# Reading the moving columns of layer 0's gate, up and down projections in blocks taken in turn from both halves

**Profiler page.** How to read it: one execution, slowest core, us unless ns; L and a number is a source line. 1 busy time by engine, 2 the same in 40 slices (tenths; PEclk the granted TensorE clock), 3 DMA queues, 4 the chain that set the end, 5 groups by cost and what they waited for, 6 DMA issues and landing times.

```text
span 2805.7 us, 37210 instructions
## 1 busy us (share of the span) xinstructions
PE 2764.0 (99%) x13558; PEld 2293.6 (82%) x13558; DVE 1580.2 (56%) x1947; ACT 1411.3 (50%) x2003; POOL 111.8 (4%) x79
## 2 busy tenths in 40 slices
PE   9999999999999999999999999999999999999998
PEld 7878888888888888887878787887888888888886
DVE  5544665545544444459696968654555445454444
ACT  5444545444444444457777677644444444444343
POOL 0000000000000000002212121000000000000000
PEclk9999999999999999999999999999999999999999
DMA  7564466666666666565454545555666666666664
GB/s 256 150 194 149 153 194 184 192 187 188 191 189 188 187 190 190 182 184 178 149 177 154 174 154 181 179 174 173 188 190 190 189 188 193 187 187 189 207 191 148
DMA packets 263891, 511.11 MB, mean 182 GB/s; under 512 B 20417, under 2 KB 20673, under 8 KB 263505
## 3 DMA queue, kind: packets, MB, share of 16 engines
q1 hardware_dynamic: 259792, 494.67, 58.4%
q0 software_dynamic: 3152, 11.57, 1.3%
q10 hardware_dynamic: 816, 3.15, 0.3%
HBM read 504.04 MB, written 5.28 MB: 182 GB/s over the span
## 4 chain that ended last, share of the span: by engine, by line
PE 91%; DVE 5%; DVEq 2%; ACT 1%; issue 1%; DMA 1%; SPq 0%; ACTq 0%
PE acc L580 28%; PE acc L586 28%; PE acc L581 28%; PE aux L807 2%; PE aux L633 2%; DVE wlo L1473 2%; DVE arena L1866 1%; DVEq L1870 1%; PE aux L801 1%; PE aux L813 1%; DVE const L1866 1%; DVE arena L1904 1%; DMA wraw<-in_l_w_in 0%; PE aux L793 0%; DVE arena L1901 0%
## 5 line engine op out<-in xcount | busy, mean ns | idle before, releaser
L1473 DVE TENSOR_TENSOR wlo<-wraw,whi 128x1024 fp32r<-128x1024 f32 x928 | 1160.1, 1259 | 1012.3 <-ACT whi L1002 1004.5
L1002 ACT ACTIVATE whi<-wraw 128x1024 fp32r<-128x1024 f32 x928 | 978.4, 1059 | 1163.7 <-PE acc L586 1086.1
L580 PE MATMUL acc<-whi,hT_hi 128*128 128x512 f32 x2624 | 1038.9, 396 | 0.9 <-ACT arena L1012 0.5
L581 PE MATMUL acc<-whi,hT_lo 128*128 128x512 f32 x2624 | 1025.6, 391 | 0.0
L586 PE MATMUL acc<-wlo,hT_hi 128*128 128x512 f32 x2624 | 704.5, 390 | 9.3 <-DVE wlo L1473 9.2
L586 PEld LDWEIGHTS acc<-wlo,hT_hi 128*128 128x128 f32 x2624 | 491.5, 188 | 118.2 <-DVE wlo L1473 16.1
L580 PEld LDWEIGHTS acc<-whi,hT_hi 128*128 128x128 f32 x2624 | 495.5, 189 | 102.9 <-ACT whi L1002 0.9
L581 PEld LDWEIGHTS acc<-whi,hT_lo 128*128 128x128 f32 x2624 | 495.2, 189 | 100.1
L580 PE MATMUL acc<-whi,arena 128*128 128x512 f32 x1088 | 428.2, 394 | 3.2 <-ACT whi L1002 3.2
L581 PE MATMUL acc<-whi,arena 128*128 128x512 f32 x1088 | 425.9, 391 | 0.0
L586 PE MATMUL acc<-wlo,arena 128*128 128x512 f32 x1088 | 293.7, 392 | 0.0
(11 more groups left out here) (254 smaller groups left out, 1227.2 us busy)
## 6 DMA issues: line engine op xcount, KB each, us to landing
wraw<-in_l_w_in SPq DMA_DIRECT2D x304, 512.0 KB, 4.2
wraw<-in_l_w_gate SPq DMA_DIRECT2D x176, 512.0 KB, 3.7
wraw<-in_l_w_up SPq DMA_DIRECT2D x176, 512.0 KB, 3.7
wraw<-in_l_w_down SPq DMA_DIRECT2D x176, 512.0 KB, 4.2
wraw<-in_l_w_out SPq DMA_DIRECT2D x96, 512.0 KB, 4.6
arena<-decay_sums POOLq DMA_DIRECT2D x16, 512.0 KB, 5.5
o_rounds<-arena POOLq DMA_DIRECT2D x3, 1024.0 KB, 4.8
arena<-o_rounds ACTq DMA_DIRECT2D x3, 1024.0 KB, 6.0
```

Source lines behind the costliest of these rows:

```text
L580: nc.tensor.matmul(pair[m], hi[:, k, tok], wh, start=first, stop=False)
L581: nc.tensor.matmul(pair[m], lo[:, k, tok], wh, start=False, stop=False)
L1002: nc.scalar.activation(whi[:, s, :], wraw[:, s, :], ACT.Copy).then_inc(hi_done, 1)
L1473: V.tensor_tensor(wlo[:, s, :], wraw[:, s, :], whi[:, s, :].bitcast(F32), ALU.subtract).then_inc(lo_done, 1)
```

**Starting point.**

| what | value |
|---|---|
| time, median of 3 | 2806.28 us (2806.24 to 2806.34) |
| span of the profiled execution | 2805.7 us |
| TensorE busy | 99% of the span |
| TensorE's share of the chain that ended last | 91% |
| VectorE, ScalarE busy | 56%, 50% |
| mean granted TensorE clock | 0.995 |
| DMA, mean over the span | 182 GB/s |

**Reference program.**

```python
def _swiglu(h, w_gate, w_up, w_down):
    return (jax.nn.silu(h @ w_gate) * (h @ w_up)) @ w_down
...
    for layer in range(DEPTH):
        h = _rmsnorm(x, norm_mix[layer])
        ...
        h = _rmsnorm(x, norm_ffn[layer])
        x = x + _swiglu(h, *ffn[layer])
    return _rmsnorm(x, final_norm)
```

**Modification.** In the matmuls of `gu0` and `dn0`, the 512 moving columns and the 512 output columns are both addressed as (8 blocks, 2 halves, 32 columns): the first 32 columns of the first half, the first 32 of the second half, the second 32 of the first half, and so on. Each column still goes to its own place in PSUM. All other projections are as they were. The tensors, the loads, the waits and the number of instructions are the same.

```diff
+LINE = 32
...
+            straight = lambda columns: columns
+
+            def crossed(columns):
+
+                return columns.rearrange("p (b a e) -> p a b e", b=2, e=LINE)
+
...
-                wh = whi[:, slot, kk * NB:(kk + 1) * NB]
+                wh = order(whi[:, slot, kk * NB:(kk + 1) * NB])
                 for m in range(M):
                     tok = slice(m * P, (m + 1) * P)
-                    nc.tensor.matmul(pair[m], hi[:, k, tok], wh, start=first, stop=False)
-                    nc.tensor.matmul(pair[m], lo[:, k, tok], wh, start=False, stop=False)
+                    nc.tensor.matmul(order(pair[m]), hi[:, k, tok], wh, start=first, stop=False)
+                    nc.tensor.matmul(order(pair[m]), lo[:, k, tok], wh, start=False, stop=False)
...
-                wl = wlo[:, slot, kk * NB:(kk + 1) * NB]
+                wl = order(wlo[:, slot, kk * NB:(kk + 1) * NB])
                 for m in range(M):
-                    mm = nc.tensor.matmul(pair[m], hi[:, k, m * P:(m + 1) * P], wl, start=False, stop=k_last)
+                    mm = nc.tensor.matmul(order(pair[m]), hi[:, k, m * P:(m + 1) * P], wl, start=False, stop=k_last)
...
+                order = crossed if name in ("gu0", "dn0") else straight
```

More of the change, by code:

```diff
@@ L575, in _, with hi_products, lo_products @@
         def _(pe):
-            def hi_products(pair, k, hi, lo, slot, kk, first):
-                wh = whi[:, slot, kk * NB:(kk + 1) * NB]
+            straight = lambda columns: columns
+            def crossed(columns):
+                return columns.rearrange("p (b a e) -> p a b e", b=2, e=LINE)
+            def hi_products(pair, k, hi, lo, slot, kk, first, order):
+                wh = order(whi[:, slot, kk * NB:(kk + 1) * NB])
                 for m in range(M):
                     tok = slice(m * P, (m + 1) * P)
-                    nc.tensor.matmul(pair[m], hi[:, k, tok], wh, start=first, stop=False)
-                    nc.tensor.matmul(pair[m], lo[:, k, tok], wh, start=False, stop=False)
-            def lo_products(pair, k, k_last, hi, slot, kk):
-                wl = wlo[:, slot, kk * NB:(kk + 1) * NB]
+                    nc.tensor.matmul(order(pair[m]), hi[:, k, tok], wh, start=first, stop=False)
+                    nc.tensor.matmul(order(pair[m]), lo[:, k, tok], wh, start=False, stop=False)
+            def lo_products(pair, k, k_last, hi, slot, kk, order):
+                wl = order(wlo[:, slot, kk * NB:(kk + 1) * NB])
                 for m in range(M):
-                    mm = nc.tensor.matmul(pair[m], hi[:, k, m * P:(m + 1) * P], wl, start=False, stop=k_last)
+                    mm = nc.tensor.matmul(order(pair[m]), hi[:, k, m * P:(m + 1) * P], wl, start=False, stop=k_last)
                 return mm
@@ L598, in gemm_block @@
                     for kk in range(2):
-                        hi_products(pair, tiles[2 * j] + kk, hi, lo, slot, kk, j == 0 and kk == 0)
+                        hi_products(pair, tiles[2 * j] + kk, hi, lo, slot, kk, j == 0 and kk == 0, order)
                     pe.wait_ge(lo_done, base_u + (j + 1))
                     for kk in range(2):
-                        mm = lo_products(pair, tiles[2 * j] + kk, 2 * j + kk == 2 * upb - 1, hi, slot, kk)
+                        mm = lo_products(pair, tiles[2 * j] + kk, 2 * j + kk == 2 * upb - 1, hi, slot, kk, order)
                     mm.then_inc(unit_used, 1)
```

**Effect.** Change in run time: +1.0%.

| kernel | time, median | range | runs |
|---|---|---|---|
| before | 2806.26 us | 2805.92 to 2806.34 | 4 |
| after | 2834.77 us | 2834.33 to 2837.51 | 4 |

The change makes the kernel slower: the ratio is 1.0103, with a 95% interval of 1.0091 to 1.0115, or 28.5 us.

The account below looks back on a forecast made before the run. The prediction took TensorE alone to bound the kernel where the change acts. It added no gain or loss in its likeliest case, since the stall would stay, and so forecast 2806 us, with a range of 2772 to 2840.

Parts of the forecast that it names:

- The likeliest case: Matmuls of the touched projections: any stall belongs to each run of 32 columns and stays; 2806 us, within 0.2% at 0.37.
- both signs: Whole kernel: faster by over 0.2% got a chance of 0.33, slower by over 0.2% got 0.30.
- TensorE alone sets the pace where the change acts: Both profile windows: TensorE busy 100.00 of 100 us, so any nanosecond a matmul gains or loses reaches the end.
- the prediction's rate: Over the 3168 touched matmuls, one nanosecond per matmul is worth 3.2 us, 0.11% of the time.
- 13.3 ns that weren't streaming: Each 512-column matmul: 226.7 ns against 213.3 of streaming; the rest grows with columns, about 0.83 ns for every 32.
- the runs stay whole: Touched matmuls: if the stall belongs to each run of 32 columns, the change leaves it as it was, 2806 us.
- The way to the other side: Touched matmuls: each of 16 runs costs one more tick, 6.7 to 13.3 ns a matmul, 2827 to 2848 us; slower 0.30.
- neighbouring addresses might be the trouble: Touched matmuls: alternating halves removes up to 13.3 ns each, 42 us: 2764 us at best, about 2785 for half; faster 0.33.

**Why the prediction was wrong.**

**The main cause.** The change slows the kernel by 28.5 us because TensorE reads its moving operand more slowly in runs of 32 float32r columns (128 bytes) than in one stretch: 236.7 ns a matmul against 226.7 in the gate and up projections. With the reads alone in that order the kernel took 2836.17 us, with the PSUM writes alone in it 2805.40 us, against 2805.09 us with neither. Why such a read is slower stays open.

**The forecast beside the time.** The likeliest case was no change, 2806 us; the kernel took 2834.77 us. That lies inside the stated range of 2772 to 2840 us, but the range reached that far only because it held both signs, and it cut off a part of its own slower case, which went up to 2848 us.

**That TensorE alone sets the pace where the change acts: right.** It was busy for all of each window before and after, at a granted clock of 1.00, and the others followed. So the lost nanoseconds reached the end undiminished: a unit went from 2.72 to 2.84 us in the gate and up projections, and a TensorE instruction cost 7.6 ns more in the down projection. Over the 3168 matmuls this is 9.2 ns each, and at the prediction's rate, 3.2 us for each nanosecond per matmul, 29.1 us, for 28.5 measured. The prediction took 2.72 us for every unit, while one of the down projection already took 2.75 us; this makes the part touched 721 us in place of 718, and changes nothing in the argument.

**That a matmul had 13.3 ns that weren't streaming, growing with its columns: read rightly, and of no use.** Taking the halves in turn took none of it away. In none of the six variants tried (reads alone, writes alone, blocks of 64 and of 16 columns, even runs before odd ones, a start 64 bytes later) did a unit of the gate and up projections come below 2.72 us. Where those 13.3 ns come from was not tested.

**That the stall would stay the same "since the runs stay whole": the step that failed.** The likeliest case so put the price of breaking one read into 16 runs at nothing, and it was 10.0 ns a matmul in the gate and up projections and 7.6 ns in the down projection. The step took a run of 32 columns to be a natural piece of the read, because 13.3 ns a matmul can be written as 0.83 ns for every 32 columns. Nothing in the profile said that the reader stops at 32 columns; that was the diff's number, laid over a total. With blocks of 64 in the same crosswise pattern the kernel took 2806.19 us, against 2805.09 us before (within the noise), and with blocks of 16 it took 2845.08 us. Against the 226.7 ns of one stretch in the gate and up projections, runs of 64 add nothing, of 32 add 10.0 ns, of 16 add 13.3 ns. Nor is it a fixed sum on top of the plain time: a unit of the down projection took 2.75 us plain and one of the gate and up projections 2.72 us, and both took 2.84 us in runs of 32 and 2.88 us in runs of 16.

**The way to the other side, one more tick for each of 16 runs, 2827 to 2848 us: right in size, not in its law.** This was the case in which the jump from run to run costs time, 0.42 to 0.83 ns each. The time lay within it, and 10.0 ns over 16 runs are 0.63 ns each. But the price is not one per run: 8 runs were free and 32 runs cost 13.3 ns, 0.42 ns each. It should have been the likeliest case, since the change itself offered nothing that a trace showed to be removed, while it did make the address pattern less plain. As it was, it got a chance of 0.30 against 0.37 for no change.

**That neighbouring addresses might be the trouble, and alternating the cure: wrong.** In runs of 32 columns taken even ones first and then odd ones, without any turn between the halves, the kernel took 2834.34 us; with the crosswise runs begun 64 bytes off, 2833.97 us. Neither the distance of the jumps (256 bytes or 1 KB from start to start) nor this shift of the runs changes the price.

The Trainium skill, "Advanced Engine Details and Errata", section "Memory Cachelines", says that "Any non-contiguous AP significantly slows down matmuls" for PSUM, and that two consecutive elements should be neighbours for best throughput. The first did not hold for this case: a PSUM output in 16 runs took 2805.40 us against 2805.09 us. The second agrees with this run, where every stretch has 32 neighbours.

For SBUF the same section of the Trainium skill gives lines of 16 bytes, with full speed when further accesses fall in the same line. Runs of 128 bytes use such lines as fully as one stretch does. By that rule they would be free, an estimate of 2806 us; here they cost 28.5 us, and the measurement decides.

**What to carry to other kernels.**

Where matmuls follow each other without a gap, each nanosecond of one is paid as often as there are matmuls, so keep the moving operand contiguous: in this kernel runs of 64 float32r columns were free and runs of 32 or 16 cost 4.4% and 5.9% of the matmul in the gate and up projections. Put a needed rearrangement of columns on the output side, where runs of 32 columns cost nothing here. And a remainder per matmul that nobody has explained is not yet something to win: first ask which row shows that the change touches its cause.

**What the runs showed of the hardware.**

- The reading of the moving operand has a price for short runs that sets in between 64 columns (256 bytes, free) and 32 columns (128 bytes, 10.0 ns per 512 columns, with the reads alone too) and then grows slowly (16 columns, 13.3 ns, with the writes in the same runs). What lies behind that shape stays open; lengths between 32 and 64, and other types, weren't tried.
- The plain pace isn't one number either: 2.72 us for twelve matmuls with the stationary operand in `hT_hi` and `hT_lo`, 2.75 us with it in `arena`. In runs of 32 both take 2.84 us. What makes the difference stays open.
- The writing to PSUM, accumulating, in 16 separated runs of 32 columns is free beside a contiguous read: 2.72 us a unit either way.
- The busy share hides all this. TensorE shows 100.00 of 100 us in each of these windows; the loss is seen in the number of instructions started (451 against 433) and in the distance of starts.
